# A SwiGLU input projection as seven half-size block products: RetNet and Conformer decoder step on one Trainium2 core

## The chip, the cores and the metric

The kernel runs on one NeuronCore of a Trainium2 chip. The metric is the device time of one execution in microseconds (us). The engines are TensorE (PE; its weight loads are listed apart as PEld), VectorE (DVE), ScalarE (ACT), GpSimd (POOL), and SyncE (SP), which issues most DMA transfers. Each engine takes its instructions in the order in which they are written; they wait for each other at semaphores (`wait_ge`).

## The reference

One layer of a decoder with two kinds of token mixing, on a prompt of 1024 tokens (with 16 meta tokens ahead) and 8 sample tokens, D_MODEL 1024, D_FF 2816, all in float32. What matters here is the end of the layer:

```
mix = concatenate([ret_out, conv_out]) @ w_out
h = h + rms_norm(mix, n_mix_post)
xf = rms_norm(h, n_ffn_pre)
gate, up = split(xf @ w_ffn_in, [D_FF])          # 1024 x 5632
h = h + rms_norm((silu(gate) * up) @ w_ffn_out, n_ffn_post)
```

## The kernel before

Activations lie transposed: channels on the 128 partitions, tokens as columns. Of the 1032 output columns three chunks of 344 are made (`OUT_CHUNKS`). Float32 products are three passes: each operand is split into a high part, rounded to float32r (ACT, `..._hi`), and the remainder (`..._lo`, DVE or POOL), and `three_pass` (L235 to L237) issues hi x hi, lo x hi and hi x lo.

The order on every engine is written out by hand, in the same staging on each: the input projection (`project`, `first_jobs`, `g_job`), retention and convolution, the output projection (`out_job`, 24 jobs), then what this document calls the norm stage, the FFN groups and the tail.

**The norm stage** is the loop `for t in range(11)` that stands on PE, ACT, DVE and POOL. For tile t of 128 tokens: PE transposes it back (`mix_back`), ACT sums the squares (`mix_sum`), DVE makes the variance (`mix_var`), POOL the power -1/2 (`mix_power`), DVE the scaled tile m_sc (`mix_scale`), POOL adds it to the residual h (L448). One step later ACT squares h (`h_sum`), DVE and POOL make the factor (`h_var`, `h_power`), DVE scales (`h_scale`, h_sc); another step later PE transposes it (`h_back`), ACT writes the high part of xf and DVE the low one. Products of group 0 stand in steps 6 to 10 (`MIX_STEPS`). The residual tiles `h` all stay in SBUF.

**The FFN groups**: 11 groups (NG) of 2 x 128 of the 2816 hidden channels, `Fori(1, NG - 1)` with the first and the last written out. For each f of a group and each chunk c, `gate_up_job` makes gate and up (8 k-blocks x 3 passes each), ACT the silu, DVE the product with up (L1119), ACT act_hi, POOL act_lo (L437). Then come 24 down jobs of 6 matmuls into PSUM banks 4 to 7; DVE adds each to `ffn_acc` (L1172), and down job j may start once job j - 4 is added:

```
pe.wait_ge(s_acc, 24 * i + j + 1)
```

Weights come through `f_raw` (three slots of 512 KB); between the down jobs' additions DVE splits two of the next group's weights (L1072).

**The tail** transposes ffn_acc back tile by tile (`out_tile`, five of nine between down jobs), normalizes, adds h and writes the result.

## Time and profile before

| | us |
|---|---|
| median of 3 runs | 1277.23 (1276.96 to 1278.9) |
| the profiled execution | 1277.41 |
| its span | 1275.6 |
| PE busy | 1230.3 |
| DVE busy | 564.5 |
| ACT busy | 343.4 |
| POOL busy | 286.1 |

The span runs from the first to the last instruction of the program; the time of the execution is 1.8 us longer. Busy times of PE are of pipelined instructions whose ends are modelled, so the time of a matmul in a row is read from the distance between starts.

### The profile page before, as it was taken

How to read it: one execution, taken by the hardware profiler on the slowest of the kernel's cores; microseconds unless marked ns; L12 is line 12 of the kernel's file. 1: busy time of each engine (PE TensorE's matmuls, PEld its weight loads, DVE VectorE, ACT ScalarE, POOL GpSimd, SP SyncE). 2: the span in 40 equal slices, each digit the busy share in tenths (PEclk: the TensorE clock that was granted, in tenths of full speed). 3: DMA queues.
4: the chain of work that ended last, by engine and by line, in shares of the span. 5: the costliest groups of instructions: out<-in, count | busy, mean ns of one | idle time of the engine just before them, and what ended most of it. 6: DMA issues, size and time to landing. Idle time of an engine off the chain costs nothing.

```text
span 1275.6 us, 19397 instructions
## 1 busy us (share of the span) xinstructions
PE 1230.3 (96%) x7890; PEld 1214.6 (95%) x7890; DVE 564.5 (44%) x832; ACT 343.4 (27%) x564; POOL 286.1 (22%) x228
## 2 busy tenths in 40 slices
PE   4999999999999998999999999999999999999995
PEld 3899999999899998899999999999999999999995
DVE  5449898834454128352423233241515151423227
ACT  5354444232244236312121111212111111121112
POOL 3056788131122036301000000101010101000016
PEclk8999999999979999999999999999999999999998
DMA  9211111120042403122111111121212112120003
GB/s 302 58 50 50 41 43 50 33 69 1 1 133 75 165 1 117 34 67 67 34 47 52 33 53 46 34 64 33 66 33 65 33 33 65 33 66 16 1 17 133
DMA packets 96145, 73.87 MB, mean 58 GB/s; under 512 B 2298, under 2 KB 88954, under 8 KB 96090
## 3 DMA queue, kind: packets, MB, share of 16 engines
q1 hardware_dynamic: 95314, 70.46, 18.1%
q10 hardware_dynamic: 784, 2.75, 0.6%
q8 instruction: 33, 0.54, 0.2%
q14 instruction: 14, 0.11, 0.0%
HBM read 66.54 MB, written 7.14 MB: 58 GB/s over the span
## 4 chain that ended last, share of the span: by engine, by line
PE 93%; DVE 3%; POOL 1%; issue 1%; ACT 1%; DMA 1%; POOLq 0%; ACTq 0%; DVEq 0%
PE ps L235 29%; PE ps L237 28%; PE ps L236 28%; PE ps L1380 1%; DMA x_st<-in_x_prompt 1%; PE ps L1347 1%; PE ps L1296 1%; PE ps L1315 1%; PE ps L1440 1%; PE ps L1441 1%; DVE w_lo L1072 1%; POOL h L448 1%; DVE h_sc L1104 0%; DVE xs_st L830 0%; DVE xf_lo L1113 0%
## 5 line engine op out<-in xcount | busy, mean ns | idle before, releaser
L235 PE MATMUL ps<-xf_hi,w_hi 128*128 128x344 f32 x1056 | 337.4, 319 | 0.9 <-DVE w_lo L1072 0.9
L237 PE MATMUL ps<-xf_lo,w_hi 128*128 128x344 f32 x1056 | 338.0, 320 | 0.0
L236 PE MATMUL ps<-xf_hi,w_lo 128*128 128x344 f32 x1056 | 337.5, 320 | 0.0
L437 POOL TENSOR_TENSOR act_lo<-sg,act_hi 128x344 fp32r<-128x344 f32 x66 | 61.7, 934 | 650.3 <-ACT act_hi L747 650.3
L235 PEld LDWEIGHTS ps<-xf_hi,w_hi 128*128 128x128 f32 x1056 | 198.2, 188 | 1.2 <-DVE w_lo L1072 1.2
L237 PEld LDWEIGHTS ps<-xf_lo,w_hi 128*128 128x128 f32 x1056 | 198.4, 188 | 0.0
L236 PEld LDWEIGHTS ps<-xf_hi,w_lo 128*128 128x128 f32 x1056 | 198.4, 188 | 0.0
L1119 DVE TENSOR_TENSOR sg<-ps,sg 128x344 f32<-128x344 f32 x66 | 34.1, 517 | 370.7 <-PE ps L237 370.6
L235 PE MATMUL ps<-xn_hi,w_hi 128*128 128x350 f32 (+1 forms) x576 | 187.6, 326 | 0.0
L237 PE MATMUL ps<-xn_lo,w_hi 128*128 128x350 f32 (+1 forms) x576 | 185.7, 322 | 0.0
L236 PE MATMUL ps<-xn_hi,w_lo 128*128 128x350 f32 (+1 forms) x576 | 185.6, 322 | 0.0
L235 PE MATMUL ps<-act_hi,fx_hi 128*128 128x344 f32 x528 | 169.0, 320 | 0.8 <-DVE sg L1119 0.8
L236 PE MATMUL ps<-act_hi,fx_lo 128*128 128x344 f32 x528 | 168.8, 320 | 0.0
L237 PE MATMUL ps<-act_lo,fx_hi 128*128 128x344 f32 x528 | 168.2, 319 | 0.0
L1172 DVE TENSOR_TENSOR ffn_acc<-ps,ffn_acc 128x344 f32<-128x344 f32 x240 | 122.2, 516 | 85.7 <-PE ps L237 85.5
L864 DVE SCALAR_TENSOR_TENSOR ps<-u,cw,ps 128x1024 f32<-128x1024 f32 x87 | 111.9, 1286 | 1.9
L237 PEld LDWEIGHTS ps<-xn_lo,w_hi 128*128 128x128 f32 x576 | 108.7, 189 | 0.0
L235 PEld LDWEIGHTS ps<-xn_hi,w_hi 128*128 128x128 f32 x576 | 108.4, 188 | 0.1
L236 PEld LDWEIGHTS ps<-xn_hi,w_lo 128*128 128x128 f32 x576 | 108.4, 188 | 0.0
L235 PEld LDWEIGHTS ps<-act_hi,fx_hi 128*128 128x128 f32 x528 | 99.3, 188 | 1.1 <-issue 1.1
L236 PEld LDWEIGHTS ps<-act_hi,fx_lo 128*128 128x128 f32 x528 | 99.5, 188 | 0.0
L747 ACT CAST act_hi<-sg 128x344 fp32r<-128x344 f32 x66 | 31.7, 480 | 250.8 <-DVE sg L1119 250.8
(167 smaller groups left out, 1507.8 us busy)
## 6 DMA issues: line engine op xcount, KB each, us to landing
f_raw<-in_w_ffn_in SPq DMA_DIRECT2D x44, 512.0 KB, 3.9
raw<-in_w_in SPq DMA_DIRECT2D x24, 512.0 KB, 3.8
f_raw<-in_w_ffn_out SPq DMA_DIRECT2D x22, 512.0 KB, 4.3
raw<-in_w_out SPq DMA_DIRECT2D x8, 512.0 KB, 5.7
out<-o_last SPq DMA_DIRECT2D x8, 512.0 KB
x_st<-in_x_prompt SPq DMA_DIRECT2D x6, 512.0 KB, 8.7
h<-in_x_prompt SPq DMA_DIRECT2D x5, 512.0 KB, 7.7
state_sb<-in_state_ret SPq DMA_DIRECT2D x4, 512.0 KB, 6.0
```

The lines of the kernel that those rows point to most:

```text
L235: nc.tensor.matmul(out, hi, mhi, start=first, stop=False)
L236: nc.tensor.matmul(out, lo, mhi, start=False, stop=False)
L237: return nc.tensor.matmul(out, hi, mlo, start=False, stop=last)
L437: g.tensor_tensor(act_lo[:, f, c0:c0 + n], sg[:, j % 2, :], act_hi[:, f, c0:c0 + n].bitcast(F32), ALU.subtract).then_inc(s_alo, 1)
L448: g.tensor_tensor(h[t][0:n, :], h[t][0:n, :], m_sc[0:n, :], ALU.add).then_inc(s_h, 1)
L747: s.copy(act_hi[:, f, c0:c0 + n], sg[:, j % 2, :]).then_inc(s_ahi, 1)
L864: v.scalar_tensor_tensor(out=win if w == 0 else tap_acc, in0=win, scalar=cw[:, ct, w:w + 1], in1=tap_acc, op0=ALU.mult, op1=ALU.add).then_ ...
L1072: v.tensor_tensor(lo, f_raw[:, raw_slot, :], hi.bitcast(F32), ALU.subtract).then_inc(f_wlo, 1)
L1119: v.tensor_tensor(sg[:, j % 2, :], ps[:, 2 + j % 2, 0:OC], sg[:, j % 2, :], ALU.mult).then_inc(s_prod, 1)
L1172: v.tensor_tensor(a, ps[:, 4 + j % 4, 0:n], a, ALU.add).then_inc(s_acc, 1)
L1296: ins = mm(ps[:, 4, hh * DH:(hh + 1) * DH], ins_k[0:rows, hh, :], ins_v[0:rows, hh, :], start=True, stop=True)
L1315: ins = mm(ps[:, 2, hh * P:(hh + 1) * P], kT[:, hh, c], qT[:, hh, c], start=True, stop=True)
```

## The change

The gate and up projections are one product of a weight matrix with the activations, and it is now done by Strassen's scheme in Winograd's form. The 1024 input channels are halved (4 k-blocks each); the 1032 columns are halved (516, `HALF`: tiles 0, 2, 4, 6 and four samples, and tiles 1, 3, 5, 7 and the others); gate and up are the two block rows. Instead of 8 block products (2 x 2 x 2) there are 7, each of 4 k-blocks x 3 passes, and each done for two column parts (`SUBW`, 256 and 260). A group has two f (called e), so 14 products (k); product p of an e takes weight operand `w_op` and activation operand `OPERAND[p]`.

Four of the seven activation operands are sums of others: `x_own_lo` (DVE) and `x_sums_14` (POOL) make them per pair of tiles in the norm stage, and they are split too (`x_sums_hi`, `x_sums_lo`). Four weight operands per e are sums: POOL makes them in `w_sums`. Every weight operand (128 x 512) is split just ahead of its product into a ring of four (`w_op_hi` on ACT, `w_op_lo` on DVE, three products ahead). Results are put together by accumulating in PSUM and by additions on DVE (`u2`, `u3`, `act2`, `act1`), and act_hi and act_lo are now of 516 columns.

The operands take the place of the residual: h lies in a ring of three tiles, is written to a scratch tensor in DRAM (`h_scr`) after its addition, and read back after the last product. The down jobs take the chunks in the order 2, 1, 0; the tail takes the tiles in `LAST_ORDER`, six of nine between down jobs. In the norm stage group 0's first seven products (of the even tiles' 256 columns) stand in steps 7 to 10. Some semaphores are shared; the stages ahead of the output projection are as before.

```diff
-FSLOTS = 6
+HALF = T_OUT // 2
+SUBW = (2 * P, HALF - 2 * P)
+RING = 4
+AHEAD = 3
...
+MIX_JOBS = [(12, 13, 14, 15, 16), (17,), (18, 19, 20), (21,), (22,), (23,), (), (), (), (), ()]
+MIX_PRODUCTS = {7: (-7, -6), 8: (-5, -4), 9: (-3, -2), 10: (-1,)}
+OPERAND = (0, 4, 2, 3, 5, 1, 6)
+LAST_ORDER = (5, 7, 1, 3, 6, 8, 0, 2, 4)
+DOWN_ORDER = (2, 1, 0)
+Y_STEPS = (9, 12, 17, 19, 21, 23)
...
+            def w_sums(gg, e, first=False):
...
+                g.tensor_tensor(t3, f_raw[:, up, half:D], f_raw[:, up, 0:half], ALU.subtract).then_inc(s_T, 1)
+                pool.wait_ge(s_T, 4 * i + 1)
+                g.tensor_tensor(t2, t3, f_raw[:, gate, 0:half], ALU.add).then_inc(s_T, 1)
+                g.tensor_tensor(f_raw[:, up, 0:half], f_raw[:, up, 0:half], f_raw[:, gate, 0:half],
+                                ALU.subtract).then_inc(s_T, 1)
+                pool.wait_ge(s_T, 4 * i + 3)
+                if not first:
+                    pool.wait_ge(s_olo, splits(gg, 7 * e))
+                g.tensor_tensor(f_raw[:, 2, 0:half] if first else f_raw[:, gate, 0:half],
+                                f_raw[:, gate, half:D], t2, ALU.subtract).then_inc(s_T, 1)
...
+                if t >= 2 and (t % 2 or t == 10):
+                    x_sums_14(t - 2)
+                if t == 6:
+                    w_sums(0, 0, first=True)
+
+            def ffn_group(gg, last=False):
+                w_sums(gg, 1)
+                act_lo_half(gg, 0, 1)
+                act_lo_half(gg, 0, 0)
+                act_lo_half(gg, 1, 1)
+                act_lo_half(gg, 1, 0)
+                if not last:
+                    w_sums(gg + 1, 0)
...
+            def x_sums_lo(t):
...
+                for i, q in enumerate((12, 20)):
+                    dve.wait_ge(s_shi, t // 2 * 2 + i + 1)
+                    v.tensor_tensor(xl[:, q:q + 8, o:o + n], xs[:, q:q + 8, o:o + n],
+                                    xh[:, q:q + 8, o:o + n].bitcast(F32), ALU.subtract).then_inc(s_slo, 1)
...
+            def ffn_group(g, first=False, last=False):
+                for k in range(14):
+                    product_step(g, k, first)
+                act1(g, 1, first, 13)
+                if not last:
+                    w_op_lo(g + 1, 0)
                 for j in range(24):
...
                     if j in (3, 7) and not last:
-                        r = 2 + j // 4
-                        f_split_lo(r, r % FRAW, FSLOTS * i + FSLOTS + r + 1)
+                        w_op_lo(g + 1, 1 + j // 4)
...
+                    for kk in range(4):
+                        q = 4 * OPERAND[p] + kk
+                        ins = three_pass(ps[:, bank, 0:SUBW[ss]], w_ring[:, k % RING, 0, kk * P:(kk + 1) * P],
+                                         w_ring[:, k % RING, 1, kk * P:(kk + 1) * P], xh[:, q, :], xl[:, q, :],
+                                         kk == 0 and p in (0, 1, 2, 4), kk == 3, p in (3, 5, 6))
+                    ins.then_inc(s_pd, 1)
```

**Three places in the engines' queues.** First ACT, steps 6 and 7 of the norm stage, which begin with the square of the transposed mix (a read of ps) and the square of h. Before, step 6 (rows 271 to 274) has no split of a weight, and step 7 begins with the silu of a gate and tile 7's square:

```order
271 L719 ACTIVATE sq_95,st<-ps 128x1024
272 L728 ACTIVATE sq_95,st<-h_113 128x1024
273 L736 CAST xf_hi_68<-ps 128x4x128
274 L736 CAST xf_hi_69<-ps 128x4x128
275 L741 ACTIVATE sg<-ps 128x344
276 L719 ACTIVATE sq_95,st<-ps 128x1024
277 L728 ACTIVATE sq_95,st<-h_114 128x1024
```

In the changed kernel (x_junk is where the squares go):

```order
264 L873 ACTIVATE x_junk,st<-ps 128x8x128
265 L873 ACTIVATE x_junk,st<-h_ring_75 128x8x128
266 L902 COPY x_a<-ps 128x1024
267 L903 CAST x_hi<-ps 128x8x128
268 L914 CAST x_hi<-x_sum 128x8x128
269 L916 CAST x_hi<-x_sum 128x8x128
270 L925 CAST w_ring<-f_raw 128x512
271 L925 CAST w_ring<-f_sum 128x512
272 L925 CAST w_ring<-f_raw 128x512
273 L873 ACTIVATE x_junk,st<-ps 128x8x128
```

Three high parts of weight operands (L925), two of them of sums that POOL makes (the third reads the last one), now stand ahead of tile 7's first square (row 273).

Second, DVE in the loop of the groups, at the turn from the products to the down jobs. Before, the products with up (L1119) go over into the additions to ffn_acc, and a weight split comes after four of them:

```order
325 L1119 TENSOR_TENSOR sg<-ps,sg 128x344 x3
326 L1167 ISA
327 L1172 TENSOR_TENSOR ffn_acc<-ps,ffn_acc 128x344
```

In the changed kernel (e_s_57 is e_s2, the up and then the product of the first column half):

```order
429 L1378 TENSOR_TENSOR e_s_57<-e_s_57,e_sg 128x260
430 L1333 ISA
431 L1334 TENSOR_TENSOR w_ring<-f_raw,w_ring 128x512
432 L1450 ISA
433 L1455 TENSOR_TENSOR ffn_acc<-ps,ffn_acc 128x344
...
440 L1333 REGISTER_ALU
441 L1334 TENSOR_TENSOR w_ring<-f_sum,w_ring 128x512
442 L1450 REGISTER_ALU
443 L1455 TENSOR_TENSOR ffn_acc<-ps,ffn_acc 128x344
```

The low part of the next group's operand 0 now stands ahead of the first addition, and that of operand 1, which reads a sum of POOL's, ahead of the fifth.

Third, POOL at the same place. Before, its loop holds six act_lo operations (L437) and nothing else. Now, at the end of a pass:

```order
158 L589 TENSOR_TENSOR act_lo<-e_s_58,act_hi 128x516
...
160 L589 TENSOR_TENSOR act_lo<-e_s_57,act_hi 128x516
...
163 L573 TENSOR_TENSOR f_sum<-f_raw 128x512
...
165 L575 TENSOR_TENSOR f_sum<-f_sum,f_raw 128x512
166 L576 TENSOR_TENSOR f_raw<-f_raw 128x512
...
169 L581 TENSOR_TENSOR f_raw<-f_raw,f_sum 128x512
```

The four sums for the next group's products stand behind the last act_lo, which itself waits for the last product's result.

## Rows read from the trace of the kernel before

**Rows 1.** The page: busy time, instructions; the chain by engine.
```profile
PE 1230.3 (96%) x7890; PEld 1214.6 (95%) x7890; DVE 564.5 (44%) x832; ACT 343.4 (27%) x564; POOL 286.1 (22%) x228
...
PE 93%; DVE 3%; POOL 1%; issue 1%; ACT 1%; DMA 1%; POOLq 0%; ACTq 0%; DVEq 0%
```

**Rows 2.** Windows: length, busy PE, PEld, DVE, ACT, POOL; clock, DMA, GB/s.
```profile
454.00:550.00 96.00, 89.50 (x603) 86.88 (x603) 48.85 (x67) 44.22 (x81) 43.29 (x32) 1.00 0.18 59
...
550.00:1230.00 680.00, 679.89 (x4322) 679.61 (x4320) 219.05 (x359) 112.37 (x178) 56.08 (x60) 1.00 0.14 43
```

**Rows 3.** Timeline, PE: start us, length us, instruction; five stretches begin.
```profile
527.28 0.43 PE L235 MATMUL ps<-xf_hi,w_hi 128*128 128x344 f32 x1
...
550.07 0.32 PE L235 MATMUL ps<-act_hi,fx_hi 128*128 128x344 f32 x1
...
572.69 0.32 PE L235 MATMUL ps<-xf_hi,w_hi 128*128 128x344 f32 x1
...
618.04 0.32 PE L235 MATMUL ps<-act_hi,fx_hi 128*128 128x344 f32 x1
...
640.66 0.32 PE L235 MATMUL ps<-xf_hi,w_hi 128*128 128x344 f32 x1
```

**Rows 4.** Timeline, PE: 48 matmuls of 350 columns lie between these two.
```profile
93.00 0.32 PE L235 MATMUL ps<-xn_hi,w_hi 128*128 128x350 f32 x1
...
100.70 0.32 PE L235 MATMUL ps<-xn_hi,w_hi 128*128 128x348 f32 x1
```

**Rows 5.** Timeline, PE: eight transposes in a row.
```profile
454.29 1.03 PE L1484 MATMUL ps<-t_sm,mixT 128*128 128x128 f32 x8
```

**Rows 6.** Groups, 549 to 1240 us: busy us, mean ns, idle before.
```profile
L237 PEld LDWEIGHTS ps<-xf_lo,w_hi 128*128 128x128 f32 x962 | 180.7, 188 | 0.0
...
L1172 DVE TENSOR_TENSOR ffn_acc<-ps,ffn_acc 128x344 f32<-128x344 f32 x225 | 114.5, 516 | 79.8 <-PE ps L237 79.8
...
L437 POOL TENSOR_TENSOR act_lo<-sg,act_hi 128x344 fp32r<-128x344 f32 x61 | 57.0, 935 | 630.2 <-ACT act_hi L747 630.2
...
L1072 DVE TENSOR_TENSOR w_lo<-f_raw,w_hi 128x1024 fp32r<-128x1024 f32 x38 | 45.6, 1219 | 13.5 <-ACT w_hi L778 13.5
...
L778 ACT CAST w_hi<-f_raw 128x1024 fp32r<-128x1024 f32 x38 | 37.8, 1043 | 0.0
```

**Rows 7.** Timeline, POOL: the additions of tiles 0, 3, 4, 5, 7, 8.
```profile
458.75 2.38 POOL L448 TENSOR_TENSOR h<-h,m_sc 128x1024 f32<-128x1024 f32 x1 [1.40 <-DVE m_sc L1089]
...
482.05 3.34 POOL L448 TENSOR_TENSOR h<-h,m_sc 128x1024 f32<-128x1024 f32 x1 [0.67 <-DVE m_sc L1089]
...
488.56 3.33 POOL L448 TENSOR_TENSOR h<-h,m_sc 128x1024 f32<-128x1024 f32 x1 [0.89 <-DVE m_sc L1089]
...
496.20 3.34 POOL L448 TENSOR_TENSOR h<-h,m_sc 128x1024 f32<-128x1024 f32 x1 [0.89 <-DVE m_sc L1089]
...
508.71 3.34 POOL L448 TENSOR_TENSOR h<-h,m_sc 128x1024 f32<-128x1024 f32 x1 [0.67 <-DVE m_sc L1089]
...
515.67 3.33 POOL L448 TENSOR_TENSOR h<-h,m_sc 8x1024 f32<-8x1024 f32 x1 [0.65 <-DVE m_sc L1089]
```

**Rows 8.** Timeline, DVE: a split that starts beside the addition of 482.05.
```profile
484.28 2.20 DVE L1072 TENSOR_TENSOR w_lo<-f_raw,w_hi 128x1024 fp32r<-128x1024 f32 x1
```

**Rows 9.** Views of two lines: ns min/median/max, first and last start.
```profile
L379 POOL TENSOR_TENSOR cacc<-cacc,tapp x29: 2391/2402/2421, 67.9 to 222.8; 128x1024 f32<-128x1024 f32 x29
...
L864 DVE SCALAR_TENSOR_TENSOR ps<-u,cw,ps x87: 1274/1290/1292, 88.0 to 258.6; 128x1024 f32<-128x1024 f32 x87
```

**Rows 10.** Timeline, PE: the same eight matmuls at two times.
```profile
323.92 1.06 PE L1315 MATMUL ps<-qT,kT 128*128 128x128 f32 x8
...
373.18 1.92 PE L1315 MATMUL ps<-qT,kT 128*128 128x128 f32 x8
```

**Rows 11.** Timeline, POOL: the first addition of the tail.
```profile
1247.13 2.41 POOL L469 TENSOR_TENSOR o_last<-o_last,h 128x1024 f32<-128x1024 f32 x1
```

**Rows 12.** DMA view, 0 to 30 us.
```profile
DMA packets 6462, 9.33 MB, mean 311 GB/s; under 512 B 297, under 2 KB 4630, under 8 KB 6455
```

More of the change, by code:

```diff
@@ new lines, in half_of, with subs_of, products, splits @@
+        def half_of(t):
+            return (t % 2) * HALF + t // 2 * P
+        def subs_of(first, k):
+            return (0, 1) if not first or k >= 7 else (0,) if k < 0 else (1,)
+        def products(g, k, s, first):
+            return k + 8 if first and k < 7 else 28 * g + 2 * k + s + 1
+        def splits(g, k):
+            return 14 * g + 7 + k + 1
+        def sub_cols(s):
+            return slice(s * SUBW[0], s * SUBW[0] + SUBW[s])
+        def w_op_ready(eng, g, k, first):
+            e, p = divmod(k, 7)
+            if k < 0:
+                e = 0
+            i = 2 * g + e
+            if p in (0, 5):
+                eng.wait_ge(fraw_in[2 if e else 0], 32 * g + 16)
+            elif p == 6:
+                eng.wait_ge(fraw_in[0 if e else 1], 32 * g + (32 if e else 16))
+            else:
+                eng.wait_ge(s_T, 4 * i + {3: 1, 1: 2, 4: 3, 2: 4}[p])
@@ new lines, in w_op @@
+        def w_op(k, first):
+            e, p = divmod(k, 7)
+            if k < 0:
+                e = 0
+            gate, up = f_raw[:, 2 if e else 0, :], f_raw[:, 0 if e else 1, :]
+            half = D // 2
+            if p == 0:
+                return gate[:, 0:half]
+            if p == 1:
+                return f_sum[:, 1, :]
+            if p == 2:
+                return f_raw[:, 2, 0:half] if first and e == 0 else gate[:, 0:half]
+            if p == 3:
+                return f_sum[:, 0, :]
+            if p == 4:
+                return up[:, 0:half]
+            return gate[:, half:D] if p == 5 else up[:, half:D]
@@ new lines, in _ @@
+            ffn_loads(0, first=True)
+            with sp.Fori(1, NG) as g:
+                ffn_loads(g)
+            sp.wait_ge(s_pd, 28 * NG)
+            for r in range(3):
+                sp.wait_ge(s_spill[r], 3 * 16)
+            sp.dma_start(g_last[:, :], n_ffn_post[0:1, :].to_broadcast([P, D])).then_inc(s_gpre, 16)
+            for t in LAST_ORDER:
+                c0, n = OUT_TILES[t]
+                sp.dma_start(h_fin[t][0:n, :], h_scr[c0:c0 + n, :]).then_inc(s_tail, 16)
+            for o, t in enumerate(LAST_ORDER):
+                c0, n = OUT_TILES[t]
+                if o in DVE_ADDS:
+                    sp.wait_ge(s_yd, sum(d <= o for d in DVE_ADDS))
+                else:
+                    sp.wait_ge(s_y, o + 1 - sum(d < o for d in DVE_ADDS))
@@ L710, in _, with junk, square, mix_sum @@
                 w_split_hi(N_IN + i - SLOTS)
-            def mix_sum(t):
+            def junk(step, n):
+                return (x0_junk if step < 6 else x1_junk)[0:n, 20:28, P:2 * P]
+            def square(dst, src, n, acc, done):
+                s.activation(dst, src.rearrange("p (k n) -> p k n", k=8), ACT.Square, accum_out=acc).then_inc(done, 1)
+            def mix_sum(t, step):
                 n = OUT_TILES[t][1]
@@ L780, in ffn_group @@
[L780 to L795 removed]
+                    h_sum(t - 1, t)
@@ new lines, in _ @@
+                if 2 <= t <= 10:
+                    x_own(t - 2)
+                if t >= 3 and (t % 2 == 0 or t == 11):
+                    x_sums_hi(t - 3)
+                if t == 6:
+                    for k in range(-7, -7 + AHEAD):
+                        w_op_hi(0, k, True)
+                for k in MIX_PRODUCTS.get(t, ()):
+                    product_step(0, k, True)
+            def ffn_group(g, first=False, last=False):
+                for k in range(14):
+                    product_step(g, k, first)
+                act_hi_half(g, 1, 0)
+                if not last:
+                    for k in range(AHEAD):
+                        act.wait_ge(s_pd, products(g, 13, 1, first))
+                        w_op_hi(g + 1, k)
@@ L1122, in _ @@
+            for t in range(12):
                 if t < 9:
@@ L1535, in out_tile, with ffn_group @@
                 ins.then_inc(s_fT, 1)
[L1537 to L1540 removed]
+            def ffn_group(g, first=False, last=False):
+                for k in range(14):
+                    product(g, k, first)
+                pe.wait_ge(s_fxlo, 2 * g + 2)
                 for j in range(24):
[L1542 removed]
+                    c, m = DOWN_ORDER[j // KT], j % KT
```

714 lines of the change are left out of this document (441 added, 273 removed).

## Prediction

> **What bounds the kernel now.** I began with the page: TensorE (PE) is busy for 96% of the span and holds 93% of the chain that ended last, VectorE (DVE) 3% [rows 1]. Then the stages. From 550 to 1230 us PE is busy 679.89 of 680 us; before that, from 454 to 550 us, 89.50 of 96 us [rows 2]. So any matmul that goes out of the long stage is time saved, and nothing else there is. The stage is a loop: gate/up products run from 572.69 to 618.04 us, the down products to 640.66 us [rows 3]. That is 45.35 us for 288 matmuls (157.5 ns each) and 22.62 us for 144 (157.1 ns), 67.97 us a group. The other engines have room: DVE is busy 219 of those 680 us, ScalarE (ACT) 112, GpSimd (POOL) 56 [rows 2]. The stage ahead of it (I call it the norm stage) is different. There POOL, DVE and ACT hand tiles round, and POOL's h additions start 6.5 us (482.05 to 488.56) and 7.6 us (488.56 to 496.20) apart [rows 7]; PE fills the time between with products, half of group 0's 288, and is short of work for 6.5 us only.
>
> **Fewer and narrower products.** A group now has 7 products x 2 blocks x 2 column parts x 12 = 336 matmuls of 256 or 260 columns, in place of 288 of 344. No row has such a width. From 350 to 344 columns the spacing falls from 160.4 ns (7.70 us for 48, [rows 4]) to 157.5. A matmul that paid for its columns at full clock and kept the rest (157.5 - 344/2.4 = 14.2 ns) would take 121.7 ns at 258 columns; one that shrank in proportion 118.1. I take the middle, 119.8 ns. Bounds: the eight 128-column transposes start 109 ns apart (1.03 us less the last one's 0.27, by seven, [rows 5]), so below 109 nothing is to be had; the two widths' own slope, 0.5 ns a column, gives 114.5. Products of a group: 336 x 0.1198 = 40.3 us against 45.35, so 5.1 us less. Groups 1 to 10: **-51 us** (-45 to -69 with 121.7 and 114.5).
>
> What feeds them, by rows [rows 6]: splitting a 128x512 operand costs ACT half of 1.04 us and some fixed part, about 0.6 us, and DVE 0.69 us (0.52 for 344, 1.22 for 1024). POOL takes 0.93 us for 344 columns and 2.38 for 1024 [rows 7], so 1.29 us for 512 and 1.30 for 516. In the middle of a group a product lasts 24 x 0.12 = 2.9 us; DVE has one split and at most four additions of 0.42 us (2.4 us) in it, and operands are made three products ahead. That is covered. If it weren't, each product late by 0.1 us would cost 1.4 us a group.
>
> **The lock.** One thing is not covered. A DVE split that reads two SBUF operands and a POOL addition don't run together: POOL's h addition took 2.38 us once and 3.33 or 3.34 us where DVE's h_sc stood beside it [rows 7]; a w_lo split took 2.20 us, not 1.22, beside that addition [rows 6, 8]; yet POOL's cacc additions (2391 to 2421 ns) never moved beside DVE's taps, which read one operand from PSUM [rows 9]. The Trainium skill ("SBUF — State Buffer", SBUF: two separate sides) calls it an exclusive lock, also for a DVE op with two SBUF inputs. These rows agree; the sum would be the same without the page.
>
> **The turn to the down products**, in each loop pass. Count from the end of product 13. DVE's act1 ends at 1.2, ACT's act_hi at 1.8, POOL's act_lo at 3.2. The split of the next group's operand 0 must wait for that: 3.2 to 3.9; only then comes acc 0 (done 4.4). Down job 4 needs its bank and would start at 3.6: 0.75 us lost. POOL's sums then run 3.9-5.2 and 5.2-6.5; the T2 operand's high half is ready at 7.2, its low half, locked out by the third sum, at 8.4; acc 4 behind it is done at 8.9, and job 8 would have started at 8.1: 0.8 us lost. The third split falls in slack. 1.5 us x 10: **+15 us** (5, if DVE slips in first, to 25).
>
> **The norm stage** (H is the start of an h addition; before: H3 482.05, H4 488.56, H8 515.67, [rows 7]). Odd steps put POOL's two x sums (2.6 us) between the h addition and the power that mix_scale waits for: 3.34 + 2.6 + 0.54 + 1.28 + 0.15 = 7.9 us. Even steps put DVE's two x_lo splits (2.44 us, locked until the addition ends) ahead of the next mix_var: 3.34 + 2.44 + 0.15 + 0.54 + 1.28 + 0.15 = 7.9. Step 6 is the worst: behind its h addition POOL makes four weight sums, alternating with DVE's splits (3.34 + 5.2 + 2 x 1.2 + 2 x 0.7 = 12.3 us), and ACT stands in w_op_hi for the last of them before it can take the next mix_sum. To the next H: 12.3 + 0.6 (high half) + 1.2 + 1.2 (the two squares) + 0.15 + 1.35 = 17 us. Step 7 has the x sums and two operand splits as well: 9.3. So H8 = 482.05 + 3 x 7.9 + 17 + 9.3 = 532.05, 16.4 us late. Behind it come x_lo splits (2.4), the last power and h_sc (2), tile 7's differences (2), operand splits and act2 (3.3), tile 8 (0.8), again x_lo (2.4) and so on: 19.5 us until product 1 of the late columns may start, at 551.6 (before, PE ran without a gap from 527.28, [rows 3]). From there 240 matmuls are left, 28.8 us, and about 2 us of stalls, an estimate, while products are only 1.5 us long and DVE makes an operand for each. The first down product: 582.4, not 550.07 [rows 3]. **+32 us**, group 0's own saving counted in; +20 if the locks and waits overlap better, +42 if each costs half as much again. The spilled h tiles and their loads stand in SP's queue, some 9 us ahead of need, 512 KB each: nothing. If that cover went, a step would wait out the rest.
>
> **The tail.** The residual comes back from DRAM after the last product: ten transfers, 4.7 MB, at the 311 GB/s of the start [rows 12] 15 us and 2 more to land, while POOL's first final addition stood at 1247.13 [rows 11], some 17 us behind the last product. It fits by nothing to spare; each us late is at most 1 us. Three tiles instead of four are left behind the last down job; a tile costs POOL a power and an addition there, 0.55 + 2.35 us. **-2.8 us** (-4 to +3).
>
> Sum: -51 + 15 + 32.3 - 2.8 = -6.5 us. The profiled execution took 1277.41 us (span 1275.6), the median is 1277.23, so both give **1271 us**.
>
> **Rivals.**
> - *The additions lock too.* ffn_acc reads PSUM and SBUF as the taps do; if it did conflict with POOL, DVE would get one operation in for each of POOL's five in the turn, six in all by 11 us, and PE would stop at down job 6 or 7: 4.5 us a group, +30: 1301 us, slower. It decides from 2.4 us a group (1.5 + (6.5 + 2.6)/10). Against it: the cacc rows. For it: no row has ffn_acc beside a long POOL operation. 18%.
> - *The norm stage folds better*, the splits running under waits that I added up: +13 instead of +32: 1252 us. For it: PE, ACT and DVE all have slack in 454 to 550 us; against: the order in each queue is fixed. 20%.
> - *The clock falls.* From 454 to 582 us PE would now have 81 us of work (26.6 of output products, 14.6 of transposes, 40.3 of group 0) and idle 47. Around 373 us, behind single-column matmuls, eight matmuls took 1.92 us, not the 1.06 us of 323.92 us [rows 10]: 1.2 GHz for 2.4. Ten us of work at the lower level in this stage cost +10: 1281 us. 12%, since the norm stage of before kept 1.00 [rows 2] with far fewer gaps. The Trainium skill ("TensorE: Matmul & The Clock Gate", HAM oscillation) warns that waits between bursts of matmuls bring the slower clock; no row here has such waits.
> - *Narrow matmuls are cheaper*, 109.5 ns: the products fall to 36.8 us a group, 3.5 less in 11 groups: 1233 us. The row at 109 ns allows it, the 14 ns above the columns' time at 344 speak against it. 7%. The same page of the Trainium skill (Back-to-back issue gap) gives N/2.4 + 2.5 ns for matmuls by themselves, 110 at 258 columns; at 344 it would say 145.8, and the trace says 157.5.
> - *The weight load sets the pace* (188 ns each, [rows 6]): 157 ns whatever the width, 336 of them 52.8 us, 12.5 more in each of 11 groups: 1408 us. The transposes at 109 ns, which load 128 columns each too, speak against it. 3%.
>
> **How the numbers follow.** The sum as it stands has 40%, spread from 1258 to 1284. A run of this kernel tells 0.2%, 2.6 us, from no change. Faster: 22 of those 40, and the two cheaper rivals, 49; same: 11 and a little of the others, 14; slower: the rest, 37. The range from 1246 to 1299 leaves out most of the last two rivals and the upper half of the lock rival.
>
> **What would show it.** Spacing in the loop's products of 118 to 122 ns; a loop pass of 64 to 65 us; two short PE waits on ffn_acc per pass, behind down jobs 3 and 7, ended by DVE; w_ring splits beside POOL's sums of up to 2 us; the h additions some 8 us apart and one pair 17 us apart; the first down product near 582 us. A loop pass above 66 us, or a first down product after 595 us, would make the forecast wrong on the slow side; one at 565 us on the other.

## The result

The changed kernel took **1263.38 us** (median of four runs, 1263.2 to 1267.1), the kernel before 1277.12 us in the same session: ratio 0.9896, 95% interval 0.9876 to 0.9916. It is faster by 13.7 us, more than twice the 6.5 us that were predicted; 1271 us was forecast, in a range of 1246 to 1299. The profiled execution has a span of 1261.4 us, 14.2 us less than before's 1275.6; the accounts below are made against that.

The page, the rows that answer to [rows 1]:

```profile
PE 1188.6 (94%) x8418; PEld 1165.9 (92%) x8418; DVE 747.9 (59%) x1204; ACT 415.1 (33%) x732; POOL 424.2 (34%) x304
...
PE 58%; issue 19%; POOL 13%; DVE 4%; DMA 3%; ACT 2%; POOLq 0%; ACTq 0%; DVEq 0%; SPq 0%
```

TensorE (PE) is busy for 94% instead of 96%, and its share of the chain that ended last fell from 93% to 58%: "issue" (time in which the engine waited for nothing that the profile shows) and GpSimd (POOL) took up the rest. Before, the chain was PE's almost throughout. Two windows say where; the columns are those of [rows 2]:

```profile
454.00:577.00 123.00, 95.59 (x647) 90.81 (x646) 81.02 (x114) 60.70 (x107) 68.47 (x48) 0.85 0.29 95
577.00:1216.00 639.00, 631.96 (x4803) 626.27 (x4802) 369.16 (x680) 167.23 (x320) 168.69 (x120) 1.00 0.16 47
```

In the loop PE is busy for 632 of 639 us. Up to the first down product it is busy for 95.6 of 123 us, and the granted clock is 0.85 there, where it was 1.00 for the whole of 454 to 550 us before. The timeline of PE, five starts that answer to [rows 3] (first product of the late columns; first down product of group 0; first product of group 1; first down product of group 1; first of the last group):

```profile
544.39 0.42 PE L313 MATMUL ps<-x_hi,w_ring 128*128 128x260 f32 x1
...
576.97 0.32 PE L313 MATMUL ps<-act_hi,fx_hi 128*128 128x344 f32 x1
...
600.88 0.28 PE L313 MATMUL ps<-x_hi,w_ring 128*128 128x256 f32 x1
...
640.93 0.32 PE L313 MATMUL ps<-act_hi,fx_hi 128*128 128x344 f32 x1
...
1215.95 0.32 PE L313 MATMUL ps<-act_hi,fx_hi 128*128 128x344 f32 x1
```

A loop pass is 640.93 - 576.97 = 63.96 us (63.9 over all ten), not 67.97; its products take 40.05 us, its down products 23.91. The first down product stands at 576.97, not 550.07.

| piece | predicted | measured on the two traces |
|---|---|---|
| up to the first down product | +32.3 | +26.9 |
| from it to the last group's | -51 + 15 = -36 | 680.64 to 638.98: -41.7 |
| tail from there | -2.8 | 44.9 to 45.5: +0.6 |
| sum | -6.5 | -14.2 |

**The turn.** VectorE (DVE), POOL and PE in the turn of group 1:

```profile
643.44 1.39 DVE L1334 TENSOR_TENSOR w_ring<-f_raw,w_ring 128x512 fp32r<-128x512 f32 x1 [1.21 <-ACT w_ring L925]
644.75 1.77 DVE L1455 TENSOR_TENSOR ffn_acc<-ps,ffn_acc 128x344 f32<-128x344 f32 x4
648.01 1.11 DVE L1334 TENSOR_TENSOR w_ring<-f_sum,w_ring 128x512 fp32r<-128x512 f32 x1 [1.50 <-ACT w_ring L925]
...
642.96 1.31 POOL L589 TENSOR_TENSOR act_lo<-e_s,act_hi 128x516 fp32r<-128x516 f32 x1 [4.14 <-ACT act_hi L944]
644.23 1.72 POOL L573 TENSOR_TENSOR f_sum<-f_raw 128x512 f32<-128x512 f32 x1
646.03 1.29 POOL L575 TENSOR_TENSOR f_sum<-f_sum,f_raw 128x512 f32<-128x512 f32 x1
647.28 1.29 POOL L576 TENSOR_TENSOR f_raw<-f_raw 128x512 f32<-128x512 f32 x1
...
645.30 0.43 PE L313 MATMUL ps<-act_hi,fx_hi 128*128 128x344 f32 x1 [0.44 <-DVE ffn_acc L1455]
...
649.60 0.43 PE L313 MATMUL ps<-act_hi,fx_hi 128*128 128x344 f32 x1 [0.25 <-DVE ffn_acc L1455]
```

The split of operand 0 (643.44) takes 1.39 us, not 0.69, beside POOL's act_lo; POOL's first sum (644.23) takes 1.72, not 1.29, beside that split. The additions into ffn_acc (644.75, four in 1.77 us, 0.44 each) lose nothing beside the same sum. PE waits twice for them, at 645.30 and at 649.60; the down stage takes 23.85 us in the mean over the passes against 22.62 before, so the two waits cost 1.23 us together.

**The norm stage.** POOL's h additions (L601) and weight sums, a pair of DVE's splits and one copy of ScalarE (ACT):

```profile
496.69 3.33 POOL L601 TENSOR_TENSOR h_ring<-h_ring,m_sc 128x1024 f32<-128x1024 f32 x1 [0.89 <-DVE m_sc L1279]
...
504.38 3.34 POOL L601 TENSOR_TENSOR h_ring<-h_ring,m_sc 128x1024 f32<-128x1024 f32 x1 [0.89 <-DVE m_sc L1279]
507.67 2.25 POOL L573 TENSOR_TENSOR f_sum<-f_raw 128x512 f32<-128x512 f32 x1
510.00 2.12 POOL L575 TENSOR_TENSOR f_sum<-f_sum,f_raw 128x512 f32<-128x512 f32 x1
...
513.88 1.61 POOL L581 TENSOR_TENSOR f_raw<-f_raw,f_sum 128x512 f32<-128x512 f32 x1
...
519.87 3.33 POOL L601 TENSOR_TENSOR h_ring<-h_ring,m_sc 128x1024 f32<-128x1024 f32 x1 [0.67 <-DVE m_sc L1279]
...
528.46 3.35 POOL L601 TENSOR_TENSOR h_ring<-h_ring,m_sc 8x1024 f32<-8x1024 f32 x1 [0.88 <-DVE m_sc L1279]
...
506.54 4.46 DVE L1328 TENSOR_TENSOR x_lo<-x_sum,x_hi 128x1024 fp32r<-128x1024 f32 x2
...
515.52 0.62 ACT L925 CAST w_ring<-f_raw 128x512 fp32r<-128x512 f32 x1 [2.75 <-POOL f_raw L581]
```

The additions stand 7.6 or 7.7 us apart, then 15.5 (504.38 to 519.87) and 8.6. In the long step POOL's four sums and DVE's splits alternate: a sum of 1.29 us takes 1.61 to 2.25, the two x_lo splits of 1.2 us take 4.46 together, and ACT gets to its third operand only when the last sum is done (515.52), with the next mix square behind it. POOL's four sums are held up by 0.96, 0.83, 0.43 and 0.32 us, that is by 0.3 to 0.4 us less than the DVE instruction beside each lasts alone (1.2, 1.2, 0.69 and 0.69 us). POOL is idle ahead of an h addition only for DVE's m_sc, nine times of nine, so no step waited for an h tile from DRAM.

**The end.** The last instruction of both kernels, after's first, then before's:

```profile
1257.15 1.23 DVE L1439 TENSOR_TENSOR o_last<-o_last,h_fin 128x1024 f32<-128x1024 f32 x1
```

```profile
1272.17 1.21 DVE L1154 TENSOR_TENSOR o_last<-o_last,h 8x1024 f32<-8x1024 f32 x1
```

It ends 42.4 us behind the last group's first down product in the one and 42.7 in the other. But from there to the end of the span it is 3.0 us now and 2.2 us before: the last tile out is now one of 512 KB and was the eight-row tile.

### The profile page after: what moved, and what is told of

Its sections match the earlier page's. It is cut to its first block, busy times and chain, and to the rows that moved or that the text cites. A ratio compares the mean times of both kernels' runs of the same rounds, so it can differ in the third digit from the quotient of the medians.

```text
span 1261.4 us, 21869 instructions
## 1 busy us (share of the span) xinstructions
PE 1188.6 (94%) x8418; PEld 1165.9 (92%) x8418; DVE 747.9 (59%) x1204; ACT 415.1 (33%) x732; POOL 424.2 (34%) x304
## 4 chain that ended last, share of the span: by engine, by line
PE 58%; issue 19%; POOL 13%; DVE 4%; DMA 3%; ACT 2%; POOLq 0%; ACTq 0%; DVEq 0%; SPq 0%
PE ps L313 17%; PE ps L315 17%; PE ps L314 17%; POOL act_lo L589 3%; DMA f_raw<-in_w_ffn_in 3%; POOL f_sum L573 2%; POOL f_sum L575 2%; POOL h_ring L601 1%; POOL o_last L633 1%; DVE w_ring L1334 1%; ACT w_ring L925 1%; POOL f_raw L576 1%; POOL f_raw L581 1%; DVE x_lo L1328 1%; PE ps L1668 1%
## 5 line engine op out<-in xcount | busy, mean ns | idle before, releaser
L313 PE MATMUL ps<-x_hi,w_ring 128*128 128x256 f32 (+1 forms) x1232 | 351.0, 285 | 7.3 <-DVE w_ring L1334 5.5
L315 PE MATMUL ps<-x_lo,w_ring 128*128 128x256 f32 (+1 forms) x1232 | 349.4, 284 | 0.0
L314 PE MATMUL ps<-x_hi,w_ring 128*128 128x256 f32 (+1 forms) x1232 | 348.8, 283 | 0.0
L313 PEld LDWEIGHTS ps<-x_hi,w_ring 128*128 128x128 f32 x1232 | 234.3, 190 | 8.3 <-DVE w_ring L1334 7.1
L314 PEld LDWEIGHTS ps<-x_hi,w_ring 128*128 128x128 f32 x1232 | 235.1, 191 | 0.0
L315 PEld LDWEIGHTS ps<-x_lo,w_ring 128*128 128x128 f32 x1232 | 234.3, 190 | 0.0
L1334 DVE TENSOR_TENSOR w_ring<-f_raw,w_ring 128x512 fp32r<-128x512 f32 x115 | 93.4, 814 | 110.0 <-ACT w_ring L925 108.0
L1455 DVE TENSOR_TENSOR ffn_acc<-ps,ffn_acc 128x344 f32<-128x344 f32 x240 | 117.7, 511 | 61.0 <-PE ps L315 60.7
L589 POOL TENSOR_TENSOR act_lo<-e_s,act_hi 128x516 fp32r<-128x516 f32 x44 | 60.8, 1382 | 221.0 <-ACT act_hi L944 221.0
L573 POOL TENSOR_TENSOR f_sum<-f_raw 128x512 f32<-128x512 f32 x22 | 33.8, 1534 | 268.9 <-DMA f_raw<-in_w_ffn_in 268.9
L925 ACT CAST w_ring<-f_raw 128x512 fp32r<-128x512 f32 x115 | 71.4, 622 | 127.1 <-PE ps L315 99.7
L313 PEld LDWEIGHTS ps<-xn_hi,w_hi 128*128 128x128 f32 x576 | 108.5, 188 | 0.1
```

The costliest lines, as they stand in the source:

```text
L313: nc.tensor.matmul(out, hi, mhi, start=first, stop=False, skip_group_check=resumes)
L314: nc.tensor.matmul(out, lo, mhi, start=False, stop=False, skip_group_check=resumes)
L315: return nc.tensor.matmul(out, hi, mlo, start=False, stop=last, skip_group_check=resumes)
L573: g.tensor_tensor(t3, f_raw[:, up, half:D], f_raw[:, up, 0:half], ALU.subtract).then_inc(s_T, 1)
L589: g.tensor_tensor(act_lo[:, e, c], src[:, :], act_hi[:, e, c].bitcast(F32), ALU.subtract).then_inc(s_alo, 1)
L925: s.copy(w_ring[:, k % RING, 0, :], w_op(k, first)).then_inc(s_ohi, 1)
```

## The experiments

All start from the changed kernel. The stretch ahead of the first h addition, the same in all of them, took from 456.7 to 460.4 us, so effects in the norm stage are counted from that addition: the first down product stands 118.9 us behind it in the changed kernel (91.3 before). Three runs whose norm stage is the same as there (e_turn, e_tail, e_noload) have 119.2, 118.9 and 119.1 us, so 0.3 us is no effect.

### e_turn: DVE's splits of the next group's operands further back

```diff
                 act1(g, 1, first, 13)
-                if not last:
-                    w_op_lo(g + 1, 0)
...
-                    if j in (3, 7) and not last:
-                        w_op_lo(g + 1, 1 + j // 4)
+                    if j in (7, 11, 15) and not last:
+                        w_op_lo(g + 1, j // 4 - 1)
```

> The changed kernel, with VectorE's splits of the next group's first three operands put behind down additions 7, 11 and 15 in place of standing ahead of addition 0 and behind 3 and 7. Nothing else moves; GpSimd's last weight sum now waits for the first split, some 3 us later. Theory (the turn's loss is the queue on VectorE: splits that the lock stretches stand ahead of the additions): both short TensorE waits of a turn go, the down products take 22.6 to 22.7 us, not 23.9, a loop pass 62.7 us, not 63.96, and the kernel about 12.5 us less, 1251 us. Rival A (the additions lock with GpSimd's sums too): the waits only move, a pass stays above 63.7 us, 1262 us. Rival B (the operands come too late for products 0 to 2 of the next group): the waits turn up at the group's start, 1258 us or more.

Measured: **1250.75 us**, ratio 0.9794 (0.978 to 0.9807). The pass is 62.65 us, the down stage 22.60. DVE and POOL in one turn, additions into ffn_acc (L1453) and a split, then three of POOL's four sums:

```profile
703.20 0.52 DVE L1453 TENSOR_TENSOR ffn_acc<-ps,ffn_acc 128x344 f32<-128x344 f32 x1 [0.36 <-PE ps L315]
...
709.29 0.68 DVE L1334 TENSOR_TENSOR w_ring<-f_raw,w_ring 128x512 fp32r<-128x512 f32 x1
...
704.43 1.28 POOL L573 TENSOR_TENSOR f_sum<-f_raw 128x512 f32<-128x512 f32 x1
...
707.03 1.30 POOL L576 TENSOR_TENSOR f_raw<-f_raw 128x512 f32<-128x512 f32 x1
710.06 1.29 POOL L581 TENSOR_TENSOR f_raw<-f_raw,f_sum 128x512 f32<-128x512 f32 x1 [1.73 <-DVE w_ring L1334]
```

No wait of PE's is left. The additions keep their 0.52 us and the sums their 1.29 while they run side by side, and the split at 709.29 its 0.68. The prediction's mechanism for the turn holds, rival A (the additions lock too) is dead, and the operands come in time. A pass is 1.25 us shorter than the changed kernel's 63.90, 12.5 us over ten passes. What the prediction charged here as 15 us was no price of the scheme, but of two places in DVE's order.

### e_norm_w and e_norm_w5: the first weight sums on DVE, in step 6 or in step 5

POOL's call goes; w_sums_first holds the same four operations for DVE. In e_norm_w it stands in step 6 ahead of the three splits, in e_norm_w5 as shown.

```diff
-                if t == 6:
-                    w_sums(0, 0, first=True)
...
+                if t == 5:
+                    w_sums_first()
+                for k in {5: (-7,), 6: (-6, -5)}.get(t, ()):
+                    w_op_lo(0, k, True)
```

> The changed kernel, with the four weight sums of the first seven products made by VectorE in step 6 of the norm stage, in place of GpSimd. Theory (step 6 is long because GpSimd's four sums of 1.3 us, stretched by the lock, stand ahead of its next power, and ScalarE waits for them in its queue): the two h additions around it stand 10 to 12 us apart, not 15.5, and the kernel ends 4 to 5 us earlier, 1259 us. Rival (later waits of the same stage take the gain, since product 0 of the late columns hangs on other things too): the additions close up but the first down product stays within 1.5 us of 577 and the time at 1262 us or more.

Measured: 1261.11 us, ratio 0.9882 (0.9867 to 0.9897). The long step is 12.6 us, and the first down product stands 116.0 us behind the first addition: 2.9 us less, where 4 to 5 were expected, and all of what the step gained. The time alone would not tell this from the changed kernel; the trace does.

> The changed kernel, with the four weight sums of the first seven products made by VectorE in step 5 of the norm stage, the first operand's split behind them and the other two splits in step 6, in place of sums on GpSimd and three splits in step 6. In the run with the sums on VectorE in step 6 the two h additions stood 12.6 us apart, since seven VectorE instructions (4.9 us) stood there ahead of the next variance; step 5 has some 3 us in which VectorE waits. Theory (a step is as long as the longest queue in it, and the odd steps have room on VectorE): the step of 15.5 us falls to 9 us, step 5 grows by less than 1, and the first down product comes 5 to 6 us earlier than in the changed kernel, counted from the first h addition (119.0 us there); 1257 us. Rival (the odd steps have no room, the work only changes places): two steps of 10 us, 3 us gained, as with the sums in step 6.

Measured: 1262.03 us, ratio 0.9885 (0.987 to 0.99); 115.5 us. The steps are now 10.6 and 8.8 us, where they were 7.7 and 15.5: the long step is gone, but the odd step had no room. The work only changed places, and 3.4 us are gained, not 5 or 6: the rival was right. DVE's four sums and POOL's activation sums in that step:

```profile
500.47 0.92 DVE L1340 TENSOR_TENSOR f_sum<-f_raw 128x512 f32<-128x512 f32 x1
501.42 1.65 DVE L1342 TENSOR_TENSOR f_sum<-f_sum,f_raw 128x512 f32<-128x512 f32 x1
503.00 1.74 DVE L1343 TENSOR_TENSOR f_raw<-f_raw 128x512 f32<-128x512 f32 x1
504.77 0.69 DVE L1345 TENSOR_TENSOR f_raw<-f_raw,f_sum 128x512 f32<-128x512 f32 x1
...
500.81 1.73 POOL L555 TENSOR_TENSOR x_sum<-x_sum,x_a 128x512 f32<-128x512 f32 x1
502.49 1.71 POOL L557 TENSOR_TENSOR x_sum<-x_a,x_sum 128x512 f32<-128x512 f32 x1
```

DVE's sums of 0.68 us take up to 1.74, POOL's of 1.28 take 1.7. Both engines had "idle" time there, and it was of no use: what has two inputs in SBUF runs on one of them at a time.

### e_norm_x: the activation sums on DVE

The two operations of x_sums_14 go from POOL's step (the lines taken out) to DVE's, behind x_own_lo (the lines put in), with waits there for DVE's own earlier splits:

```diff
-                if t >= 2 and (t % 2 or t == 10):
-                    x_sums_14(t - 2)
...
+                if t in (3, 5, 7, 9, 10):
+                    x_sums_14(t - 2)
```

> The changed kernel, with the two sums over the activations (128x512 each, one pair for each two token tiles) made by VectorE behind its two differences, in place of GpSimd. Theory (in the odd steps GpSimd's two sums stand between the h addition and the next power, about 1 us more than what VectorE and ScalarE need anyway): odd steps shrink from 7.6 to 6.7 us, step 7 from 8.6 to 7 us, and less is left behind the last h addition: 3 to 5 us less, 1259 us. Rival (VectorE is then as late as GpSimd was, 1.4 us more in its queue ahead of the next variance): the steps stay at 7.6 us, no change, 1263 us, or 2 us more.

Measured: 1263.63 us, ratio 0.9897 (0.9882 to 0.9912). The odd steps fell to 6.6 us, as expected; but 15.5 stayed, 8.6 became 8.1, one even step grew from 7.6 to 7.8, and the stretch behind the last addition from 15.9 to 16.8 us. 1.5 us are left, half of the least that was expected, and the times can't show it.

### e_twice_sbuf and e_twice_psum: one DVE instruction done twice

```diff
# e_twice_sbuf, in steps 2, 4, 6, 8: inputs h and gain_fp, both in SBUF
+                if t in (1, 3, 5, 7):
+                    v.scalar_tensor_tensor(out=h_sc[0:n, :], in0=h[t % 3][0:n, :],
...
# e_twice_psum, in the same steps: inputs ps2 (PSUM) and x_hi (SBUF)
+                        v.tensor_tensor(xl[:, 0:8, o:o + n], src[:, :, 0:n], xh[:, 0:8, o:o + n].bitcast(F32),
```

> The changed kernel, with VectorE scaling the tile into h_sc twice in steps 2, 4, 6 and 8 of the norm stage (1.27 us more each, both inputs in SBUF, the same result written again). It stands beside GpSimd's h addition. Theory (the lock makes a step as long as the sum of what GpSimd and VectorE do with two inputs in SBUF): each of these steps grows by 1.2 us, 6.0 to 7.2, 7.6 to 8.8 and 15.5 to 16.7 between h additions, and the h addition or the x_lo splits behind it take longer by as much; the first down product stands 122.5 to 124 us behind the first h addition, not 119. Rival (only VectorE's queue counts, the kind of input doesn't): this run and the one that doubles an instruction with a PSUM input grow alike.

> The changed kernel, with VectorE's x_lo split of the first eight operand blocks done twice in steps 2, 4, 6 and 8 of the norm stage (1.2 us more each, one input in PSUM and one in SBUF, the same result written again). It stands one place further in VectorE's queue than the doubled one of the twin run. Theory (the lock sums only instructions with two inputs in SBUF, and VectorE otherwise waits for GpSimd's h addition to end there): the steps grow by 0.3 us or less, and the first down product stands 119 to 120 us behind the first h addition. Rival (VectorE's queue is the step): 1.2 us for each step, as in the twin run.

Measured: 1270.65 us with the SBUF inputs and 1265.35 us with the PSUM input, one run each. The first down product stands 127.1 and 119.3 us behind the first addition: 8.2 us for four instructions of 1.27 us, and 0.4 us for four of 1.22. First the SBUF run, both h_sc instructions and POOL's addition beside them, then the PSUM run, both x_lo splits and the addition:

```profile
491.23 1.27 DVE L1296 SCALAR_TENSOR_TENSOR h_sc<-h_ring,st,gain_fp 128x1024 f32<-128x1024 f32 x1
492.54 3.27 DVE L1300 SCALAR_TENSOR_TENSOR h_sc<-h_ring,st,gain_fp 128x1024 f32<-128x1024 f32 x1
...
491.39 3.33 POOL L602 TENSOR_TENSOR h_ring<-h_ring,m_sc 128x1024 f32<-128x1024 f32 x1 [0.67 <-DVE m_sc L1280]
```

```profile
491.84 1.22 DVE L1308 TENSOR_TENSOR x_lo<-ps,x_hi 128x1024 fp32r<-128x1024 f32 x1
493.10 1.22 DVE L1311 TENSOR_TENSOR x_lo<-ps,x_hi 128x1024 fp32r<-128x1024 f32 x1
...
490.81 3.34 POOL L602 TENSOR_TENSOR h_ring<-h_ring,m_sc 128x1024 f32<-128x1024 f32 x1 [0.89 <-DVE m_sc L1280]
```

The second h_sc instruction starts at 492.54 and ends at 495.81: POOL's addition ends at 494.72, and the 1.27 us of work come behind it, so it took 3.27. The PSUM splits take 1.22 each beside the same addition. The lock theory holds and DVE's queue alone does not explain it. The theory was still too kind: an instruction that comes too late for the lock waits for a whole instruction of the other engine, so that the distances between the additions grew by 1.6, 1.5, 2.3 and 0.6 us and the stretch behind the last one by 2.3, where 1.2 was expected for each of the four. Of the two figures for the whole stage not all is the lock: the doubled instructions are different ones, at different places in the queue, and the doubled split fills time in which DVE would otherwise stand in front of two splits from SBUF until POOL's addition ends (494.15). The rows of single instructions are free of this. That the lock is held for the whole instruction, and that a DVE instruction with two inputs in SBUF takes part in it, is what the Trainium skill says ("SBUF — State Buffer", SBUF: two separate sides); these rows agree.

### e_fill: matmuls added where PE waits in the norm stage

```diff
+                if t in (5, 6):
+                    fill({5: 16, 6: 30}[t], 1)
...
+                if t in (7, 8):
+                    fill(16, 1)
```

> The changed kernel, with 142 matmuls (256 columns) added in the norm stage where TensorE waits, written to a PSUM bank that is free there and never read; nothing else is changed. Theory (the fall of the granted clock between 492 and 545 us costs time on the path, above all in the first products of the late columns, 225.8 ns apart instead of 118, and in the products just ahead of them): the stage's matmuls go at 118 ns throughout and the first down product comes 3 to 4 us earlier, counted from the first h addition; 1260 us. Rival A (the slow matmuls lie in TensorE's waits, the path is on GpSimd, VectorE and ScalarE): less than 1 us. Rival B (the added matmuls stand ahead of transposes that others wait for): 1 to 3 us more.

Measured: 1263.15 us, ratio 0.9893 (0.9878 to 0.9908). 134 matmuls were added, not 142 (PE has 8552 instead of 8418). Windows of the changed kernel, then of this one:

```profile
485.00:530.00 45.00, 27.01 (x141) 23.47 (x139) 34.31 (x38) 25.11 (x39) 35.64 (x25) 0.66 0.26 94
530.00:545.00 15.00, 8.30 (x55) 7.89 (x56) 13.99 (x22) 7.43 (x16) 6.59 (x6) 0.84 0.02 3
```

```profile
485.00:530.00 45.00, 33.53 (x240) 31.60 (x238) 34.51 (x38) 25.00 (x39) 35.67 (x25) 0.92 0.27 95
530.00:545.00 15.00, 11.24 (x94) 10.83 (x95) 13.99 (x22) 7.44 (x18) 6.47 (x6) 1.00 0.02 2
```

The granted clock rose from 0.66 to 0.92 and from 0.84 to 1.00. The transposes of those steps, 217 ns apart in the changed kernel, are 109 or 113 ns apart; and the h additions stand where they stood to 0.1 us, with the first down product at 119.0 us. The fall of the clock is real and costs nothing here: it lies in PE's waits, and rival A was right. The late columns show how. First the start of their second product in the changed kernel, then the starts of the first and the second in this one:

```profile
547.08 0.36 PE L313 MATMUL ps<-x_hi,w_ring 128*128 128x260 f32 x1
```

```profile
543.88 0.28 PE L313 MATMUL ps<-x_hi,w_ring 128*128 128x260 f32 x1
...
546.81 0.36 PE L313 MATMUL ps<-x_hi,w_ring 128*128 128x260 f32 x1 [1.32 <-DVE x_lo L1328]
```

In the changed kernel the first product (from 544.39) runs at 217 ns a matmul, and the second follows 2.69 us behind its start. Here it runs at 119 to 120 ns, and the second follows after 2.92 us all the same: PE waits for DVE's x_lo splits. From the second product up to the first down product each start here is 0.26 to 0.29 us earlier than there, as the first h addition is (0.35 us), whatever the clock had been.

### e_widths: the pace of a matmul by its columns

```diff
+                        w = SUBW[1] if ss else (256, 128, 192, 160, 224, 96, 64)[p]
...
-                                         w_ring[:, k % RING, 1, kk * P:(kk + 1) * P], xh[:, q, :], xl[:, q, :],
+                                         w_ring[:, k % RING, 1, kk * P:(kk + 1) * P], xh[:, q, 0:w], xl[:, q, 0:w],
```

> The changed kernel, whose products of the early columns read and write 256, 128, 192, 160, 224, 96 and 64 columns for products 1 to 7 in place of 256 each; the columns beyond are left out of the result, the number of matmuls and all else stays. What is read is the spacing of the 12 matmuls of each product, not the time. Theory A (columns at full clock plus a fixed part of 12 ns): 105 ns at 224 columns, 92 at 192, 79 at 160, 65 at 128, 52 at 96, 39 at 64. Theory B (in proportion, 0.46 ns a column): 103, 88, 74, 59, 44, 29. Theory C (a floor by the weight load, as the transposes of 128 columns at 109 ns might show): 109 ns for all of them. A floor in between would show as the width from which the spacing stays put.

It took 1256.42 us, which says little; what was to be read is in the trace. Starts of the first matmul of a product, and of the next product, twelve matmuls on (256, 128 and 224 columns):

```profile
667.23 0.28 PE L313 MATMUL ps<-x_hi,w_ring 128*128 128x256 f32 x1
...
668.65 0.28 PE L313 MATMUL ps<-x_hi,w_ring 128*128 128x260 f32 x1
...
670.09 0.22 PE L313 MATMUL ps<-x_hi,w_ring 128*128 128x128 f32 x1
...
671.38 0.33 PE L313 MATMUL ps<-x_hi,w_ring 128*128 128x260 f32 x1
...
678.42 0.27 PE L313 MATMUL ps<-x_hi,w_ring 128*128 128x224 f32 x1
...
679.75 0.29 PE L313 MATMUL ps<-x_hi,w_ring 128*128 128x260 f32 x1
```

So 12 matmuls take 1.42 us at 256 columns, 1.33 at 224 and 1.29 at 128. By the starts inside a product: 117.9 ns at 256 columns, 111.1 at 224, 109.4 at 192, 108.5 at 160, 107.0 at 128, 105.5 at 96, 104.1 at 64. Theory C was the nearest, with a floor that still falls a little: A and B fail from 224 columns down. These matmuls each come with new weights of 128 columns; the transposes, which do too, stand 109 ns apart [rows 5]. The Trainium skill ("TensorE: Matmul & The Clock Gate", LDWEIGHTS (loading the stationary operand)) gives a weight load as its columns over 1.2 GHz, 106.7 ns for 128. The floor lies there within 3 ns on either side, from 64 to 192 columns; that the weight load is its cause is not shown, since no run loads fewer columns. The same page's formula for matmuls by themselves (Back-to-back issue gap), N/2.4 + 2.5 ns, gives 109 at 256 columns, and the trace has 118. At 256 to 260 columns this kernel stands just above the floor: narrower parts would bring little. All that the narrowing took from a pass, down to 64 columns, is 1.03 us (39.02 us of products for 40.05).

### e_tail and e_noload: what the end waits for

```diff
# e_tail
-Y_STEPS = (9, 12, 17, 19, 21, 23)
+Y_STEPS = (9, 12, 17, 18, 20, 22)
# e_noload
-                sp.dma_start(h_fin[t][0:n, :], h_scr[c0:c0 + n, :]).then_inc(s_tail, 16)
...
-                    pool.wait_ge(s_tail, 9 * 16)
+                    pool.wait_ge(s_gpre, 32)
```

> The changed kernel, with the transposes of the fourth, fifth and sixth finished token tile put behind down products 18, 20 and 22 in place of 19, 21 and 23. Product 23 is the last, so that before this edit four tiles are still to do behind it, as in the kernel before; now three are. Theory (the tail behind the last down product is a chain of about 2.4 to 2.9 us a tile on GpSimd and VectorE): 2 to 2.8 us less, 1261 us. Rival (the additions wait for the tiles from DRAM, 16 us behind the last gate product, and not for the transposes): no change, 1263 us.

Measured: 1263.88 us, ratio 0.9907 (0.9893 to 0.992). The stretch behind the last down product fell from 18.3 to 16.5 us, but the last group's down stage grew from 27.2 to 29.3, since the transposes now stand between its products: 45.8 us in all, not 45.5. No gain: what the stretch behind the last product lost, the stage ahead of it took. The rival's reason, the loads, is what the next run looks at.

> The changed kernel without the nine loads that bring the residual rows back at the end, and without the waits for them: the last additions add the gain's rows in place of the residual's, so the result lacks the residual. Theory (the loads are hidden: the first final addition stands 15.7 us behind the last gate product, when its own tile is ready): within 1 us of the changed kernel, 1263 us. Rival (the loads hold up the first additions, and those the rest): the first addition on GpSimd comes 2 us earlier or more and the end 1 to 3 us earlier, 1261 us.

Measured: 1263.63 us, ratio 0.9902 (0.9887 to 0.9917). The first final addition stands 16.3 us behind the last group's first down product with the loads and without them, and the end 45.45 us behind it in both. The loads from the scratch are hidden, with little to spare: in the changed kernel the DMA engines are busy until about 1230 us (a share of 0.90 from 1229 to 1230, 0.13 in the next us and 0.00 from 1231 to 1232), and the first addition stands at 1232.28.

### e_best and e_best6: the edits together

The edits of e_turn, e_norm_x and e_norm_w5 (e_norm_w in e_best6), and

```diff
-LAST_ORDER = (5, 7, 1, 3, 6, 8, 0, 2, 4)
+LAST_ORDER = (5, 7, 1, 3, 6, 0, 2, 4, 8)
...
-                pe.wait_ge(s_acc, 4 + 24 * (NG - 1) + (8 if o < 2 else 16 if o < 6 else 24))
+                pe.wait_ge(s_acc, 4 + 24 * (NG - 1) + (8 if o < 2 else 16 if o < 5 else 24))
```

> Three edits of the earlier runs together, and one more: VectorE's splits of the next group's first operands behind down additions 7, 11 and 15; both activation sums on VectorE; the first weight sums on VectorE in step 5; and the eight-row tile last in the order of the final tiles, so that the transfer that ends the kernel is of 32 KB, not 512 KB. Theory (the gains are in different places and add up): 12.5 for the turns, 3.4 and 1.6 in the norm stage, 0.7 at the end: 1263.4 less 18.2, 1245 us, ratio 0.975. Rival (the norm edits give less together, since both load VectorE's odd steps): 1248 us.

> The same four edits, but with the first weight sums on VectorE in step 6 and not in 5. Theory (where the sums stand is of no matter, since a step is the sum of the locked work): 0.5 us more than the kernel with the sums in step 5, as in the single runs (116.02 and 115.51 us from the first h addition to the first down product): 1245.5 us. Rival (with the activation sums in the odd steps too, step 6 is the better place): 1 us less than it.

Measured: **1244.67 us**, ratio 0.9746 (0.9733 to 0.9759), and 1245.85 us, ratio 0.976 (0.9744 to 0.9776). The gains add up: passes of 62.65 us, the first down product 113.8 us behind the first addition (114.5 in e_best6), and 44.9 us of tail in place of 45.5, with 2.2 us behind the last instruction. e_best is 32 us faster than the kernel before, against the 13.7 of the change as it was made; which step the weight sums stand in can't be told apart by time.

## Where the prediction was right, and where it was wrong

The direction was right, and so were the long stage as the place of the gain, the two waits of the turn and the long step of the norm stage. The sum was too small by 7.7 us: the loop came out 5.7 us better than forecast, the norm stage 5.4 us better, the tail 3.4 us worse.

- **The norm stage, +32.3, measured +26.9**: the single term that failed by most. Each queue item was set behind the one before it, end to end. Counted from the first h addition the stage grew by 27.6 us, 4.7 less than forecast. Three steps put at 7.9 us were 7.6 to 7.7 (0.65 less in all), the step of 17 was 15.5, that of 9.3 was 8.6. Most of the 1.5 us of the long step is the lock: POOL's sums and DVE's splits were added up in full (12.3 us with the h addition) and took 11.1 (504.38 to 515.49), since the four DVE instructions hold POOL up by 2.54 us and not by 3.8. Behind the last h addition 50.35 us were forecast and 48.5 measured. "Product 1 of the late columns", with 240 matmuls left, is the second, counted from 0 as product 13 is: put 19.5 us behind that addition, it started after 18.6 (547.08), and the 240 matmuls took 29.9 us, not 30.8, stalls and all. The other 0.7 us lie ahead of the first addition, where the kernel was not changed and runs differ by more than that: luck.
- **The turn, +15, measured +12.3.** Right in place, number and cause of the waits, sized 1.5 us a pass, measured 1.23.
- **What bounds the kernel, and the products, -51, measured -53.0.** Right. 119.8 ns a matmul was taken, a pass measures 40.05 us for 336 matmuls, 119.2 ns. The choice "the middle" between fixed part and proportion hit by luck: neither formula describes the pace (e_widths), and the rival "109.5 ns" has the pace of a width that this change doesn't reach.
- **A term that is missing.** Another 1.0 us of the loop's gain comes from the last turn, where the kernel before waited for DVE's product with up (L1119, at 1230.71) and the prediction had nothing.
- **The tail, -2.8, measured +0.6.** Wrong in kind. "Three tiles instead of four are left behind the last down job": the sixth tile was put behind job 23, and job 23 is the last, so four are left as before, and five of nine stand between down jobs, not six. The order of PE's instructions showed that, and I counted entries of a tuple. e_tail, which really leaves three, gains nothing either. Nor did I look at the last tile's size, worth 0.8 us.
- **The rivals.** The additions don't lock (e_turn). The clock fell, as that rival said, and as the Trainium skill warns for waits between bursts ("TensorE: Matmul & The Clock Gate", HAM oscillation); the price of ten us was wrong, since it charged slow matmuls to a path that wasn't PE's (e_fill). Of "the norm stage folds better" a quarter came true: 5.4 of 19 us. There is a floor under the pace of a matmul with new weights, at 104 to 111 ns and not at the 157 of that rival.
- **The DRAM scratch.** "It fits by nothing to spare" was right enough: hidden (e_noload).

What stays open: what sets the floor, what makes the step from 111 ns at 224 columns to 118 at 256 and 157 at 344, and whether another order in the norm stage gets below the 113.8 us of e_best.

## What to carry to other kernels

When a scheme trades matmuls for elementwise sums, count the sums of VectorE and GpSimd with two inputs in SBUF as one queue: in this norm stage it was their sum, less 0.3 to 0.4 us for each change of hands, that a step had to hold. Give them to VectorE, where the same sum takes 0.69 us and not 1.29, and keep them away from instructions that another engine waits for. A short wait once per loop pass is worth more than a long one once: 1.25 us in each of ten passes were 12.5 us, for moving three calls. And a fall of the clock counts only where TensorE is what the rest waits for.
